# Adding the skip term D x in the eviction of y on VectorE

## What was changed

Four scalar_tensor_tensor operations of VectorE, each of 128 by 128 elements, compute x * D + p_yd into p_yT. ScalarE's copy goes, and so do GpSimd's scaling of x and its addition, with their two semaphores. In VectorE's order the new y_out(c) stands behind the state update of chunk c and ahead of the gate and the weight split (`lo`) of that chunk. TensorE and the gating of y now wait for the count of y_out.

```diff
--- before.py
+++ after.py
@@ -521,7 +521,7 @@
         seg_made, exp_made, g_made, yo_done, yd_done = (sem(n) for n in ("seg_made", "exp_made", "g_made", "yo_done", "yd_done"))
         st_done, y_made, st_made, ytr_done, yT_made = (sem(n) for n in ("st_done", "y_made", "st_made", "ytr_done", "yT_made"))
         y_gated, sq_made, sq_added, yh_made, yl_made = (sem(n) for n in ("y_gated", "sq_made", "sq_added", "yh_made", "yl_made"))
-        xdec_made, st_scaled, skip_made, y_skipped = sem("xdec_made"), sem("st_scaled"), sem("skip_made"), sem("y_skipped")
+        xdec_made, st_scaled = sem("xdec_made"), sem("st_scaled")
         seq, acc_out, gs_in = sem("seq"), sem("acc_out"), sem("gs_in")
         blk = ctx.enter_context(nc.Block())
 
@@ -578,27 +578,14 @@
                 pool.wait_ge(hi_made, g * NW + 1)
                 pool.tensor_tensor(w_lo[:, 0], raw[:, 0], w_hi[:, 0].bitcast(F32), ALU.subtract).then_inc(lo0_made, 1)
 
-                def add_skip(c):
-                    ch = slice(c * P, (c + 1) * P)
-                    pool.wait_ge(yT_made, g * TT + c + 1)
-                    pool.wait_ge(skip_made, g * TT + c + 1)
-                    pool.tensor_tensor(yT[:, :, ch], yT[:, :, ch], xcT[:, 0:NX, ch], ALU.add).then_inc(y_skipped, 1)
-
                 pool.wait_ge(gs_in, 16 * (g + 1))
                 for c in range(TT):
-                    ch = slice(c * P, (c + 1) * P)
                     pool.wait_ge(xdt_made, g * TT + c + 1)
                     if c < TT - 1:
                         pool.tensor_tensor(x_dec[:], x_dt[:], bc(gs[:, 2, c, :].unsqueeze(2), XG), ALU.mult).then_inc(xdec_made, 1)
-                    if c:
-                        add_skip(c - 1)
                     if 0 < c < TT - 1:
                         pool.wait_ge(yo_done, g * (TT - 1) + c)
                         pool.tensor_tensor(state[:], state[:], bc(gs[:, 4, c, :].unsqueeze(2), XG), ALU.mult).then_inc(st_scaled, 1)
-
-                    pool.tensor_tensor(xcT[:, 0:NX, ch], xcT[:, 0:NX, ch], bc(gcol[:, 1, :].unsqueeze(2), [P, NX, P]),
-                                       ALU.mult).then_inc(skip_made, 1)
-                add_skip(TT - 1)
                 for j in range(NX):
                     pool.wait_ge(sq_made, g * NX + j + 1)
                     pool.wait_ge(sq_added, g * NX + j + SQ_CREDIT)
@@ -640,14 +627,6 @@
                     act.wait_ge(pre_made, g * NXBC + i + 1)
                     act.activation(cvb[:, CONV - 1:], xcT[:, i, :], ACT.Tanh).then_inc(th_made, 1)
 
-                def y_out(c):
-                    if c:
-                        act.wait_ge(ytr_done, g * (TT - 1) + c)
-                    else:
-                        act.wait_ge(yd_done, g * TT + 1 + SEG_CREDIT)
-                    act.activation(yT[:, :, c * P:(c + 1) * P], ps_yd[:].rearrange("p (j l) -> p j l", l=P),
-                                   ACT.Copy).then_inc(yT_made, 1)
-
                 def z_half(j, b):
 
                     if b == 0:
@@ -671,11 +650,8 @@
                     act.activation(seg[:, c % 2], seg[:, c % 2], ACT.Exp).then_inc(exp_made, 1)
                     act.wait_ge(cbm_made, g * TT + c + 1)
                     act.activation(b_tok[:], ps_cb[:, P:2 * P], ACT.Copy).then_inc(bt_made, 1)
-                    if c:
-                        y_out(c - 1)
                     for j, b in z_ready[c]:
                         z_half(j, b)
-                y_out(TT - 1)
                 z_half(NX - 1, 0)
                 for j in range(NX):
                     if j == 1:
@@ -741,6 +717,17 @@
                     dve.wait_ge(proj_read, g * (2 * NPROJ) + 2 * (NXBC + j) + 2)
                     dve.scalar_tensor_tensor(zT[:, j, :], cvb[:, CONV - 1:], 1.0, zT[:, j, :],
                                              ALU.add, ALU.mult).then_inc(z_made, 1)
+
+                def y_out(c):
+                    ch = slice(c * P, (c + 1) * P)
+                    if c:
+                        dve.wait_ge(ytr_done, g * (TT - 1) + c)
+                    else:
+                        dve.wait_ge(yd_done, g * TT + 1 + SEG_CREDIT)
+                    for j in range(NX):
+                        ins = dve.scalar_tensor_tensor(yT[:, j, ch], xcT[:, j, ch], gcol[:, 1, j:j + 1],
+                                                       ps_yd[:, j * P:(j + 1) * P], ALU.mult, ALU.add)
+                    ins.then_inc(yT_made, 1)
 
                 dve.wait_ge(gs_in, 16 * (g + 1))
                 segments(0)
@@ -770,6 +757,7 @@
                                               ALU.add).then_inc(st_made, 1)
                         else:
                             dve.tensor_copy(state[:], ps_x[:].rearrange("p (h d) -> p h d", d=HEAD_DIM)).then_inc(st_made, 1)
+                    y_out(c)
                     if c == 0:
                         lo(NXBC + 2)
                     for j, b in z_ready[c]:
@@ -789,7 +777,7 @@
                     dve.scalar_tensor_tensor(yl[:, j, :], yT[:, j, :], gcol[:, 0, j:j + 1], yh[:, j, :].bitcast(F32),
                                              ALU.mult, ALU.subtract).then_inc(yl_made, 1)
 
-                dve.wait_ge(y_skipped, g * TT + TT)
+                dve.wait_ge(yT_made, g * TT + TT)
                 y_gate(0)
                 y_gate(1)
                 for j in range(NX):
```

## What the kernel has to compute

```
y = ssd_chunked(xs * dt[..., None], dt * A, Bm, Cm) + d_skip[:, None] * xs    # 1024 tokens, 32 heads of 64
y = y.reshape(b, s, SSD_INNER) * silu(z)                                      # SSD_INNER = 2048
return rmsnorm(y, ssd_norm_g)
# ssd_chunked, for each of 8 chunks of 128 tokens:
#   Y_diag = (L * C B^T) X;   Y_off = exp(A_cs) * (C prev_state);   prev_state carried from chunk to chunk
```

## The kernel as it stood

| | before |
|---|---|
| time, median (range) | 2219.17 us (2218.54 to 2221.28) |
| profiled execution: time, span | 2221.12 us, 2218.8 us |
| TensorE busy | 2004.1 us, 90% |
| VectorE busy | 1533.7 us, 69% |
| ScalarE busy | 940.3 us, 42% |
| GpSimd busy | 551.6 us, 25% |
| ScalarE's copy of p_yd (L648) | 32 times, median 593 ns |
| GpSimd's addition to p_yT (L585) | 32 times, median 2252 ns |

### Profiler output for the unedited kernel

The page is one execution under the profiler, slowest core; times in us unless marked ns, Lnnn a source line. Parts: engine busy times, 40 slices in busy tenths (PEclk is TensorE's granted clock), DMA queues, the critical chain, the costliest instruction groups (busy, mean ns, idle before and its releaser), DMA issues. The chain is left out here.

```text
span 2218.8 us, 29341 instructions
## 1 busy us (share of the span) xinstructions
PE 2004.1 (90%) x9577; PEld 1576.3 (71%) x9577; DVE 1533.7 (69%) x1775; ACT 940.3 (42%) x1195; POOL 551.6 (25%) x372
## 2 busy tenths in 40 slices
PE   5799899989998998899999989949999999999970
PEld 3377678768776876687888868837777777777760
DVE  2647846974785588376222245369999999999975
ACT  2223412331332234124111132128888888888852
POOL 0002510530152035000000000003554554444430
PEclk9899999999999999899999999859999999999995
DMA  9722121212111221312222223157999977999946
GB/s 322 245 72 67 49 70 48 77 40 68 57 60 49 67 67 38 123 31 56 67 69 73 61 84 125 66 221 286 331 386 389 392 278 281 376 388 387 387 195 244
DMA packets 193169, 371.06 MB, mean 167 GB/s; under 512 B 12630, under 2 KB 120614, under 8 KB 193094
## 3 DMA queue, kind: packets, MB, share of 16 engines
q1 hardware_dynamic: 173606, 299.94, 38.5%
q0 software_dynamic: 14736, 53.26, 6.2%
q10 hardware_dynamic: 4754, 16.82, 2.2%
HBM read 338.23 MB, written 31.74 MB: 167 GB/s over the span
## 5 line engine op out<-in xcount | busy, mean ns | idle before, releaser
L1807 DVE TENSOR_TENSOR p_w_lo<-p_raw,p_w_hi 128x1024 fp32r<-128x1024 f32 x420 | 557.8, 1394 | 6.0 <-ACT p_w_hi L1749 5.2
L1749 ACT ACTIVATE p_w_hi<-p_raw 128x1024 fp32r<-128x1024 f32 x420 | 446.0, 1064 | 133.8 <-PE p_g L103 93.4
L101 PE MATMUL p_pair<-p_hT_hi,p_w_hi 128*128 128x512 f32 x1024 | 416.7, 407 | 15.2 <-POOL p_w_lo L579 11.5
L103 PE MATMUL p_pair<-p_hT_hi,p_w_lo 128*128 128x512 f32 x1024 | 401.3, 392 | 0.0
L102 PE MATMUL p_pair<-p_hT_lo,p_w_hi 128*128 128x512 f32 x1024 | 401.1, 392 | 0.0
L101 PEld LDWEIGHTS p_pair<-p_hT_hi,p_w_hi 128*128 128x128 f32 x1024 | 193.6, 189 | 63.0 <-issue 24.9
L102 PEld LDWEIGHTS p_pair<-p_hT_lo,p_w_hi 128*128 128x128 f32 x1024 | 193.8, 189 | 44.4 <-issue 6.7
L103 PEld LDWEIGHTS p_pair<-p_hT_hi,p_w_lo 128*128 128x128 f32 x1024 | 193.5, 189 | 40.9
L1711 POOL TENSOR_TENSOR p_yb<-p_yb,p_g 128x1024 f32<-128x1024 f32 x35 | 118.5, 3387 | 128.5 <-ACT p_yb L1769 128.5
L1090 DVE TENSOR_TENSOR p_w_lo<-p_raw,p_w_hi 128x1024 fp32r<-128x1024 f32 x36 | 44.1, 1225 | 153.9 <-ACT p_w_hi L1033 153.6
L1703 POOL COPY p_x_row<-p_tokens 128x1 uint32 (+1 forms) x35 | 83.0, 2370 | 214.8 <-PE p_x L1862 186.6
(11 more groups left out here) (356 smaller groups left out, 3816.7 us busy)
## 6 DMA issues: line engine op xcount, KB each, us to landing
p_raw<-in_w SPq DMA_DIRECT2D x384, 512.0 KB, 6.5
p_raw<-in_w_in SPq DMA_DIRECT2D x64, 512.0 KB, 4.1
p_ada<-in_ada_w SPq DMA_DIRECT2D x24, 1024.0 KB, 8.1
p_seg<-acs_rows ACTq DMA_DIRECT2D x32, 512.0 KB, 3.7
p_x<-in_x SPq DMA_DIRECT2D x16, 512.0 KB, 8.7
p_raw<-in_w_branch_ssd SPq DMA_DIRECT2D x16, 512.0 KB, 3.5
p_y<-y_rows SPq DMA_DIRECT2D x16, 512.0 KB, 6.6
acc_ssd<-p_acc SPq DMA_DIRECT2D x8, 512.0 KB, 2.6
```

The costliest lines, as they stand in the source:

```text
L101: pe.matmul(out, hi, rhs_hi, start=start, stop=False)
L103: return pe.matmul(out, lo, rhs_hi, start=False, stop=stop)
L1749: act.activation(w_hi[:, split_slot(i)], raw[:, slot], ACT.Copy).then_inc(hi_made, 1)
L1807: dve.tensor_tensor(w_lo[:, split_slot(i)], raw[:, raw_slot(i)], w_hi[:, split_slot(i)].bitcast(F32), ALU.subtract).then_inc(lo_made, 1)
```

## A guess before measuring

The prediction took TensorE to bound the chunks. Chunks at -0.3 us a group and a group's end 1.3 to 1.5 us later made about +1.1 us a group, +4 us in four groups: 2223 us, range 2213 to 2231.

## Timing with the edit

The kernel now needs 0.87% more time.

The changed kernel takes 2239.02 us, median of four runs (2235.59 to 2242.52), against 2219.43 us before (four runs): a ratio of 1.0087, 95% interval 1.007 to 1.0105. It is 20 us slower.

What follows compares the result with a forecast made beforehand.

Steps and rivals of the forecast that it cites:

- TensorE bounds the chunks: Eight chunks of each group: TensorE bounds them, waiting only 1.5 us for the state update and 1.7 us for masked segments.
- Without GpSimd's skip work (its scaling of x by D and its addition to y) VectorE's segments are faster: VectorE's eight segment operations: 1.65 us with GpSimd idle, 3.24 us with it at work; VectorE wins 1 to 1.5 us a chunk.
- So the state update comes sooner and most of the 1.5 us of waits for it goes: Chunks of a group: four new operations cost about 0.9 us a chunk, so most of TensorE's 1.5 us of waits goes.
- Later x_dt in the three chunks behind a gate or split: Three chunks a group: x_dt and the segment product come 0.3 to 0.6 us later, together about +1.2 us.
- The end of the group: Group's end: gate and split follow y_out, so the gating starts 1.3 to 1.5 us later, all of it counting.
- The clock: TensorE's granted clock: the prediction had no term for it.
- The way in which the prediction saw the kernel get faster: 1.7 us of segment waits also go, gate and split end faster: 2 us won a group, 2211 us; faster by over 0.2%: 0.17.

## Review

### Why the prediction was wrong

The prediction was 2223 us, range 2213 to 2231, for 1.1 us lost in each of the four groups. It was 2239.02 us. A group loses 3.3 us, and three of the four lose 1.6 to 3.0 us more.

**The main cause** of the slower kernel is where y_out stands in VectorE's program: behind a wait for TensorE's last addition, and ahead of the gate, the split and the next chunk's x_dt (VectorE's product of the transposed x and dt, the first work of a chunk). With the same four operations moved behind gate and split in every chunk the kernel took 2216.9 us (ratio to before 0.9991), and with them moved on, behind the masked C B^T of the next chunk, 2205.6 us (0.9943), where the change as made has 1.0087. So it isn't the work that VectorE took over: the same work in another place makes the kernel no slower than before.

**TensorE bounds the chunks: right.** Every loss shows as a wait of TensorE or as its clock.

**Without GpSimd's skip work (its scaling of x by D and its addition to y) VectorE's segments are faster: right, its worth undersized.** The eight segment operations went from 3.24 to 1.83 us. With that work taken out of the kernel before and nothing put in its place (a kernel that leaves out D x), the chunks of a group took 3.7 us less, where the prediction had at most 1.5.

**"So the state update comes sooner and most of the 1.5 us of waits for it goes": this step failed.** The waits for the state update went, all of them, but the time did not. In each ordinary chunk (no gate or split ahead of it) x_dt now starts 0.6 us after x's transposes, because y_out runs until then, and TensorE waits 0.31 us for the product of the segments and the masked C B^T instead: 8.45 us before, 8.45 after. Without either wait such a chunk takes 8.06 us, as it did with y_out behind the masked C B^T. The prediction had taken one wait out of the chain and not asked what the next one would be.

**Later x_dt in the three chunks behind a gate or split: right in kind, too small.** The prediction had x_dt 0.3 to 0.6 us later, from no row. Counted from TensorE's last addition, x_dt of chunk 5 (chunks numbered from 0) starts after 3.35 us instead of 2.32: it is later by the whole 1.0 us of y_out, since gate and split had started with the end of that addition before. The four operations take 1.04 us, not 0.9, a minor term. With both steps, a group's chunks were to get 0.3 us shorter and got 2.1 us longer (59.3 to 61.4 us, first to last transposes).

**The end of the group: right, a little too large.** Gate and split wait for y_out and the gating of y starts later: forecast 1.3 to 1.5 us, measured 1.2.

**The clock was not in the sum at all, and no reason was given: this step failed too.** Where gate and split wait for y_out, TensorE stands still for 2.6 us, and in three of four groups its granted clock then fell to 0.50 (1.2 GHz) for some microseconds, which cost 1.6, 1.6 and 3.0 us. With a wait of 1.1 us, as before the change, or 0.9, as with y_out moved back, it did not fall there. The kernel before had shown such a fall elsewhere: behind TensorE's wait of 3.49 us ahead of the branch product the granted clock was 0.50 from 472 to 474 us. The Trainium skill, "TensorE: Matmul & The Clock Gate", section "What's actually happening", has a gate that halves the clock of an idle TensorE; the trace agrees with that, and shows also that the same wait does it in one group and not in another.

In the profiled execution the four groups lose 19.4 us where 4.4 were forecast. Of the 15 us between, 9.6 are the chunks (2.4 a group), 6.2 the clock, and the end of the groups takes 0.8 off.

**The way in which the prediction saw the kernel get faster** was that VectorE also gives back TensorE's 1.7 us of waits for the segment product, 2 us won a group in all. The product did not get faster: it stayed at 1.97 us. What holds it is x_dec, GpSimd's scaling of x_dt, which the change leaves:

```profile
436.98 1.04 POOL L585 TENSOR_TENSOR p_x_dec<-p_x_dt,p_gs 128x512 f32<-128x512 f32 x1 [5.43 <-DVE p_x_dt L737]
```

In this ordinary chunk of the changed kernel x_dec ran to 438.02 us and the product, started at 437.13, ended at 439.10, 1.08 us after it. In the last chunk, which has no x_dec, it took 1.23 us, and with y_out put between, so that the product started when x_dec had ended, 1.22. With GpSimd's skip work taken out and x_dec left it kept its 1.97. The Trainium skill says why, on the page "SBUF — State Buffer", section "SBUF: two separate sides": VectorE and GpSimd share a pair of ports that the instruction which starts first locks for its whole length, and a VectorE operation with two SBUF inputs has to wait for it if GpSimd's reads SBUF. The trace agrees: the product (two SBUF inputs) ended as if it had stood still until x_dec's end, while y_out, which reads one input from PSUM, took 1.12 us beside x_dec and 1.12 without it.

A gain of that size was there to be had, 3.3 us a group (201.90 to 198.60 us) with the operations behind the masked C B^T; the place gave it away.

### What to carry to other kernels

An operation that waits for another engine holds up everything behind it in its engine's program: before it is placed, look in the timeline for what ran in that idle stretch, since this now waits as well. A wait that is taken out of a chain is worth only the distance to the next one, so follow the chain a full turn. If two engines block each other at a known place, an operation that doesn't take part in the blocking is nearly free there: an ordinary chunk took 8.06 us with the four operations in that place, and 8.06 us in the kernel that had neither them nor GpSimd's skip work. Between this place and the one of the change lay 33 us.

### What the runs showed of the hardware

- A product of two SBUF operands on VectorE, 128x1024 in float32, took 1.22 us alone and 1.97 us whenever GpSimd's multiplication of 1.04 us had started 0.15 us ahead of it. Four operations of 128x128 with one operand in PSUM took 1.12 us in both cases.
- The idle time that the profile gives a row can be less than the gap costs: a chunk with a shown wait of 0.19 us for the state update became 0.39 us shorter when the wait went. Without a wait (kernel after, 434.09 and 434.98 us) x's transposes started 0.89 us after the start of the addition ahead of them, which is shown with 1.05 us; with the shown wait of 0.19 us (kernel before, 435.04 and 436.28 us) they started 1.24 us after it.
- TensorE's granted clock fell to 0.50 after a wait of 2.6 us in three of four groups of one execution and stayed at 1.00 in the other. With the last y_out alone moved, the same wait was followed by a fall in two of four.
- With y_out behind gate and split in the last chunk, the gating started 2.15 us sooner after y_out's start (1.16 instead of 3.31 us). This changed which VectorE operations ran beside GpSimd's additions of squares, and 1.2 us of the gain went back in the stretch behind it.
